# Router and expert entry of a two-block model: sums from the transposed residual, one joint program to the end, operands split by halves

## The diff under test

The norm ahead of the router is replaced: the raw residual is transposed and multiplied by the router matrix times the gain, the root of the row is multiplied in on the sums, and the shift enters as a term rbias that is made earlier. The joint block stays open to the end of the kernel. The first weight splits of the experts move ahead of and between the router's steps, xg is split by halves, the buffers are cleared by ScalarE instead of GpSimd and waited for at first use, and the gates are computed after the gather. The numbers of keep_busy matmuls change.

```diff
+        class RouterNorm(Norm):
...
+                def turned_copy(h):
...
+                    nc.scalar.copy(AT[:, 4 * h:4 * h + 4, 0:P], pb[h][:].rearrange("p (f t) -> p f t", f=4)).then_inc(columns, 1)
+                nc.scalar.activation(stat[:, 8:9], const("rms_eps"), ACT.Sqrt)
+                act.wait_ge(summed, self.sums + 2)
+                nc.scalar.activation(xn[:, 0, :], resid[:, 0, :], ACT.Square, accum_out=stat[:, 0:1]).then_inc(squares, 1)
+                act.wait_ge(squares, self.squares + 1)
+                nc.scalar.activation(stat[:, 6:7], stat[:, 0:1], ACT.Sqrt, scale=1.0 / D, bias=const("rms_eps")).then_inc(rooted, 1)
+                turned_copy(0)
+                turned_copy(1)
...
+                act.wait_ge(squares, self.squares + 4)
+                nc.scalar.activation(stat[:, 7:8], stat[:, 3:4], ACT.Sqrt, scale=1.0 / D, bias=stat[:, 5:6]).then_inc(rooted, 1)
+                for t in range(TT):
+                    act.wait_ge(normed, self.normed + t + 1)
+                    nc.scalar.activation(xn[:, t, :], resid[:, t, :], ACT.Copy, scale=stat[:, 6 + t:7 + t]).then_inc(rooted, 1)
...
+                for h in range(2):
+                    dve.wait_ge(turned, 4 * self.turns + 3 + h)
...
+            def pe(self, pe, before=0, behind=0):
+                def turn(t, h):
+                    pe.wait_ge(summed, self.sums + 2 * t + h + 1)
+                    for f in range(4):
+                        ins = nc.tensor.transpose(pb[2 * t + h][:, f * P:(f + 1) * P], resid[:, t, (4 * h + f) * P:(4 * h + f + 1) * P], ident)
+                    ins.then_inc(turned, 1)
+                def sums_of(t, h):
+                    if t == 0:
+                        pe.wait_ge(columns, 4 + h + 1)
+                    else:
+                        pe.wait_ge(at_ready[2 + h], splitting[0] - skipped[0] + 1)
+                    for k in range(4 * h, 4 * h + 4):
+                        ins = nc.tensor.matmul(pb[4][:, t * EXPERTS:(t + 1) * EXPERTS], AT[:, k, t * P:(t + 1) * P], rgain[:, k, :],
+                                               start=(k == 0), stop=(k == KT - 1))
+                    return ins
+                turn(0, 0)
+                turn(0, 1)
+                turn(1, 0)
+                sums_of(0, 0)
+                turn(1, 1)
+                sums_of(0, 1)
+                sums_of(1, 0)
+                sums_of(1, 1).then_inc(routed, 1)
...
+        def moe_lo(dve, n, j, lo=0, hi=BLK):
...
+            if hi == BLK:
+                ins.then_inc(taken, 1)
+            else:
+                dve_step.mark(ins)
...
+                        if routes:
+                            sp.dma_start(router[:], a["moe_router_2"][0].rearrange("(k p) n -> p k n", p=P)).then_inc(late_in, 16)
...
+                        if routes:
+                            pe.wait_ge(router_terms, 2)
+                            nc.tensor.matmul(pb[3][:, 0:KT * EXPERTS], const("ones"), rshift[:].rearrange("p k e -> p (k e)"),
+                                             start=True, stop=True).then_inc(router_terms, 1)
...
+                        if routes:
+                            for j in range(2):
+                                moe_hi(act, 0, j)
...
+                        if routes:
+                            dve.wait_ge(late_in, 48)
+                            for z, by in ((rgain, gain2[:, 1, 1, :]), (rshift, mods[:, 1, 3 * KT:4 * KT])):
+                                nc.vector.tensor_tensor(z[:], router[:], by.rearrange("p (k a) -> p k a", a=1).broadcast_to([P, KT, EXPERTS]),
+                                                        ALU.mult).then_inc(router_terms, 1)
...
+                        if routes:
+                            dve.wait_ge(router_terms, 3)
+                            dve_step.mark(nc.vector.reduce_sum(rbias[:], pb[3][:, 0:KT * EXPERTS].rearrange("p (k e) -> p e k", k=KT), AX))
+                            moe_lo(dve, 0, 0)
                         add_projected(dve, n1 + 4, gates[l][:, 0, :], zz)
...
-        mixer(1, norm.no, moe_first - 2, lambda: Norm(gain_of(1, 1), shift(1, 1), turns=7, parts=False))
...
+        mixer(1, norm.no, moe_first - 2, lambda: RouterNorm(None, turns=7, parts=False))
...
-                def _(pool):
...
-                    dve.wait_ge(routed, 1)
-                    L(nc.vector.tensor_copy(lg[:].rearrange("p t e -> p (t e)"), pb[0][:, 0:TT * E]))
-                    for n in range(2):
-                        s1, eq = w3[n], w3[3]
-                        L(nc.vector.reduce_max(m[:, n, :], lg[:], AX))
-                        L(tt(eq[:], lg[:], wide(m[:, n, :]), ALU.is_equal))
-                        L(ts(eq[:], eq[:], -100.0, 100.0, ALU.mult, ALU.add))
-                        L(tt(eq[:], eq[:], iota8, ALU.add))
-                        L(nc.vector.tensor_reduce(m[:, 2 + n, :], eq[:], AX, ALU.min))
-                        L(tt(s1[:], iota8, wide(m[:, 2 + n, :]), ALU.is_equal))
...
-                    L(ts(w3[4][:].rearrange("p t e -> p (t e)"), pb[1][:, 0:TT * E], 1.0, None, ALU.add))
-                    L(tt(w3[4][:], w3[4][:], w3[2][:], ALU.mult))
...
-        close_joint(stages)
...
                 if t == 0:
+                    pe.wait_ge(m_st, 1)
                     pe.wait_ge(m_oe, s * 2 + 2)
...
             def pe_pass(pe, e, n, second, span, kind):
                 if kind == "extra":
                     gather(pe, n)
-                pe.wait_ge(m_xlo, n + 1)
                 def up(name, c, bank):
                     for half in range(2):
+                        if name == "gate" and c == 0:
+                            pe.wait_ge(m_xlo, n * 2 + (half + 1))
...
-                act.wait_ge(m_xg, n * 2 + 2)
-                nc.scalar.copy(xp[0][:], xg[:]).then_inc(m_xhi, 1)
+                for half in range(2):
+                    act.wait_ge(m_xg, n * 2 + (half + 1))
+                    w = slice(4 * half, 4 * half + 4)
+                    nc.scalar.copy(xp[0][:, w, :], xg[:, w, :]).then_inc(m_xhi, 1)
...
             def dve_gathered(dve, n):
+                def low(half):
+                    dve.wait_ge(m_xhi, n * 2 + (half + 1))
+                    w = slice(4 * half, 4 * half + 4)
+                    nc.vector.tensor_tensor(xp[1][:, w, :], xg[:, w, :], xp[0][:, w, :].bitcast(F32), ALU.subtract).then_inc(m_xlo, 1)
+                low(0)
                 dve.wait_ge(m_gath, n * 2 + 2)
+                dve.wait_ge(m_xg, n * 2 + 1)
                 for k in range(4):
                     ins = nc.vector.tensor_scalar(xg[:, 4 + k, :], pb[2][:, k * P:(k + 1) * P], gain_of(1, 1)(4 + k),
                                                   shift(1, 1)(4 + k), ALU.mult, ALU.add)
                 ins.then_inc(m_xg, 1)
-                dve.wait_ge(m_xhi, n + 1)
-                nc.vector.tensor_tensor(xp[1][:], xg[:], xp[0][:].bitcast(F32), ALU.subtract).then_inc(m_xlo, 1)
+                low(1)
...
             def second_passes(eng, one_pass):
+                eng.wait_ge(m_gc, 1)
...
-                @block.gpsimd
-                def _(pool):
-                    for z in oe:
-                        pool.memset(z[:].bitcast(F32), 0.0).then_inc(m_oe, 1)
-                    pool.memset(ST[:].bitcast(F32), 0.0).then_inc(m_st, 1)
...
                 @block.tensor
                 def _(pe):
-                    keep_busy(7, 2)
+                    sel = w3[2]
+                    keep_busy(7, 3)
+                    pe.wait_ge(r_top, 1)
...
+                    nc.tensor.matmul(pb[1][:, 2 * E:3 * E], const("ones"), sel[:, 1, :], start=False, stop=True).then_inc(routed, 1)
+                    pe.wait_ge(rooted, roots_made[0])
+                    keep_busy(7, 1)
                     gather(pe, 0)
-                    keep_busy(7, 4)
-                    pe.wait_ge(m_st, 1)
+                    keep_busy(7, 1)
                     all_passes(pe, pe_pass)
...
                 @block.scalar
                 def _(act):
+                    zeros = lambda *shape: const("causal", P, 1).rearrange("p (a b) -> p a b", a=1).broadcast_to([P, *shape])
+                    moe_hi(act, 0, 2)
+                    nc.scalar.copy(yacc[:], zeros(TT, D)).then_inc(m_y, 4)
+                    act.wait_ge(r_top, 2)
+                    nc.scalar.activation(m[:, 4, :], m[:, 4, :], ACT.Exp).then_inc(r_exp, 1)
                     act_gathered(act, 0)
+                    for z in oe:
+                        nc.scalar.copy(z[:].rearrange("p (a b) -> p a b", a=2), zeros(2, D // 2)).then_inc(m_oe, 1)
+                    nc.scalar.copy(ST[:].rearrange("p (a b) -> p a b", a=2), zeros(2, P)).then_inc(m_st, 1)
                     all_passes(act, act_pass)
...
                 @block.vector
...
+                    dve.wait_ge(routed, 1)
+                    for t in range(TT):
+                        ins = stt(lg[:, t, :], pb[4][:, t * E:(t + 1) * E], stat[:, 6 + t:7 + t], rbias[:], ALU.mult, ALU.add)
+                    L(ins)
```

(159 more changed lines are left out.)

## What the kernel has to compute

```python
def moe(h, router, wg, wu, wd):
    logits = (h @ router).astype(jnp.float32)
    vals, idx = lax.top_k(logits, TOP_K)            # TOP_K = 2 of 8 experts
    w = jax.nn.softmax(vals, axis=-1)
    gates = jnp.sum(jax.nn.one_hot(idx, N_EXPERTS, dtype=jnp.float32) * w[..., None], axis=-2)
    y = jnp.zeros_like(h)
    for e in range(N_EXPERTS):
        y = y + gates[..., e:e + 1].astype(h.dtype) * swiglu(h, wg[e], wu[e], wd[e])
    return y
...
        x = x + g1 * (jnp.concatenate([lru, att], axis=-1) @ w_out[l])
        h = rmsnorm(x, ln2_g[l]) * (1.0 + sc2) + sh2
...
            f = moe(h, moe_router[j], moe_w_gate[j], moe_w_up[j], moe_w_down[j])
        x = x + g2 * f
    return rmsnorm(x, final_g)
```

## Baseline

| | before |
|---|---|
| median of 3 runs | 2156.87 us |
| the profiled execution, its own time | 2154.37 us |
| its span | 2152.5 us |
| granted TensorE clock, mean | 0.982 |
| TensorE matmuls busy | 2078.0 us (97%) |
| VectorE busy | 1736.8 us (81%) |
| ScalarE busy | 1254.3 us (58%) |
| moved by DMA | 534.09 MB, mean 248 GB/s |

### Its profile

The page is one execution under the profiler, slowest core; times in us unless marked ns, Lnnn a source line. Parts: engine busy times, 40 slices in busy tenths (PEclk is TensorE's granted clock), DMA queues, the critical chain, the costliest instruction groups (busy, mean ns, idle before and its releaser), DMA issues. The chain is left out here.

```text
span 2152.5 us, 31983 instructions
## 1 busy us (share of the span) xinstructions
PE 2078.0 (97%) x12620; PEld 1783.5 (83%) x12621; DVE 1736.8 (81%) x1989; ACT 1254.3 (58%) x1260; POOL 52.1 (2%) x87
## 2 busy tenths in 40 slices
PE   8999999998999999999999999999999999999996
PEld 7889996977789978889988868888888888888884
DVE  6758887797688878778788678888888888988886
ACT  5554445531354455753345657777777777777774
POOL 0000000000000000000000000000000000000000
PEclk9999999998799999999999999999999999999998
DMA  6347861301377644378864339898989999989894
GB/s 248 138 178 275 299 238 61 117 21 41 119 272 256 253 161 157 118 299 297 298 250 142 118 122 370 329 377 325 365 335 367 334 355 339 368 334 372 337 368 170
DMA packets 79070, 534.09 MB, mean 248 GB/s; under 512 B 11648, under 2 KB 13056, under 8 KB 15216
## 3 DMA queue, kind: packets, MB, share of 16 engines
q1 hardware_dynamic: 71440, 481.04, 60.0%
q0 software_dynamic: 7376, 51.25, 6.4%
q10 hardware_dynamic: 144, 0.26, 0.0%
HBM read 531.47 MB, written 1.05 MB: 247 GB/s over the span
## 5 line engine op out<-in xcount | busy, mean ns | idle before, releaser
L2609 DVE TENSOR_TENSOR weights_lo<-ring,weights_hi 128x2048 fp32r<-128x2048 f32 x288 | 656.4, 2290 | 92.7 <-ACT weights_hi L2603 90.7
L2603 ACT CAST weights_hi<-ring 128x2048 fp32r<-128x2048 f32 x288 | 550.7, 1916 | 157.1 <-DMA ring<-in_experts 64.8
L668 PE MATMUL bank<-acts_hi,weights_hi 128*128 128x256 f32 x1600 | 457.9, 286 | 9.6 <-DVE acts_lo L524 5.2
L373 DVE TENSOR_TENSOR weights_lo<-ring,weights_hi 128x2048 fp32r<-128x2048 f32 x162 | 370.3, 2290 | 114.2 <-ACT weights_hi L365 112.8
L365 ACT CAST weights_hi<-ring 128x2048 fp32r<-128x2048 f32 x162 | 308.9, 1909 | 249.8 <-PE bank L668 221.7
L668 PE MATMUL bank<-acts_lo,weights_hi 128*128 128x256 f32 x1600 | 452.0, 282 | 0.0
L668 PE MATMUL bank<-acts_hi,weights_lo 128*128 128x256 f32 x1600 | 451.9, 282 | 0.0
L668 PEld LDWEIGHTS bank<-acts_hi,weights_hi 128*128 128x128 f32 x1600 | 302.9, 189 | 18.9 <-issue 12.9
L2754 PE MATMUL bank<-weights_hi,xg_hi 128*128 128x512 f32 x768 | 306.7, 399 | 1.7 <-DVE xg_lo L2874 0.8
L668 PEld LDWEIGHTS bank<-acts_lo,weights_hi 128*128 128x128 f32 x1600 | 302.9, 189 | 2.6 <-issue 1.4
L668 PEld LDWEIGHTS bank<-acts_hi,weights_lo 128*128 128x128 f32 x1600 | 302.8, 189 | 0.0
(11 more groups left out here) (447 smaller groups left out, 2741.4 us busy)
## 6 DMA issues: line engine op xcount, KB each, us to landing
ring<-in_experts SPq DMA_DIRECT2D x288, 1024.0 KB, 5.5
ring<-in_dense SPq DMA_DIRECT2D x162, 1024.0 KB, 5.0
ada<-in_ada POOLq DMA_DIRECT2D x48, 1024.0 KB, 5.2
silu_c<-in_c SPq DMA_DIRECT2D x3, 512.0 KB, 6.2
resid<-in_x SPq DMA_DIRECT2D x1, 1024.0 KB, 6.7
out<-resid SPq DMA_DIRECT2D x2, 512.0 KB, 2.6
cst<-in_consts SPq DMA_DIRECT2D x1, 649.5 KB, 8.8
kh<-in_rwkv_g SPq DMA_DIRECT2D x1, 512.0 KB, 7.7
```

What stands on the lines that cost most here:

```text
L373: nc.vector.tensor_tensor(split[1][:, n % SPLITS, :], ring[:, n % RING, :], split[0][:, n % SPLITS, :].bitcast(F32), ALU.subtract).then_in ...
L668: ins = nc.tensor.matmul(bank[:, f * T:(f + 1) * T], split[w][:, m % SPLITS, k * 256 + f * P:k * 256 + (f + 1) * P], acts[x][:, k, :], sta ...
L2603: nc.scalar.copy(split[0][:, (moe_first + j) % SPLITS, :], ring[:, slot, :]).then_inc(hi_ready, 1)
L2609: nc.vector.tensor_tensor(split[1][:, at, :], ring[:, (moe_first + j) % RING, :], split[0][:, at, :].bitcast(F32), ALU.subtract).then_inc( ...
```

## Timing with the edit

New time over old: 0.9968, so close to no change.

| | before | after |
|---|---|---|
| median, 20 runs each | 2159.24 us (2154.77 to 2167.98) | 2152.03 us (2147.94 to 2159.56) |
| ratio | | 0.9968, 95% interval 0.9959 to 0.9977 |
| the profiled execution, its own time | 2154.37 us | 2152.80 us |
| its span | 2152.5 us | 2151.0 us |
| TensorE matmuls busy | 2078.0 us (97%) | 2087.0 us (97%) |

The change is worth 7.2 us by the medians (6.9 by the ratio), about half of the 13.3 us that were forecast; the range ended at 2150. Before's profiled execution happens to be a short one for its kernel, so the spans of the two traces differ by 1.5 us only.

What follows compares the result with a forecast made beforehand. The prediction took TensorE as busy throughout each expert pass, so savings ahead of it shorten the kernel: 12.2 us from the chain, plus 1.5 at the final norm, less 0.4, together 13.3, giving 2143.5 us, range 2138 to 2150.

Steps and rivals of the forecast that it cites:

- The chain of small steps: Between the last residual addition and the first expert matmul, 30.5 us of short dependent steps would shrink by 12.2 us.
- router sums, end of the additions to the filler matmuls: After the last addition only transposes, a copy and about eight sums remain, ending near 1245.3 instead of 1251.0: 5.7 us saved.
- top two: In the router, the top-two steps shrink from 15 linked operations to 11: 0.5 us saved.
- filler ahead of the counts: Before the counts, the same three fillers start earlier, with none around the transposes: 0.7 us more charged.
- counts, slot numbers, Sel, until the gather: From the fillers to the gather, 6.1 us become about 2.9, with counts, two small operations and Sel left: 3.2 us saved.
- gather until the first expert matmul: From the gather's start to the first expert matmul, working by halves takes about 5.1 us instead of 8.6: 3.5 us saved.
- a wait in the first pass: In the first expert pass the third weight split now comes late: 0.4 us taken off the gain.
- The end: At the final norm VectorE idles 3.27 us at a block boundary; 1.5 us of it counted as saved.
- What the chain loses should arrive at the end of the kernel: Behind the chain TensorE is busy for all of an expert pass, so the chain's 12.2 us should shorten the whole kernel.
- The rival named: In seven later gathers, halves make VectorE wait twice for ScalarE, losing 2.6 us per pass: 2162 us; slower by over 0.2%: 0.03.

## Review

### Why the prediction was half right

**The chain of small steps: right.** The prediction summed 12.2 us saved between the last addition to the residual and the first expert matmul. The two traces show 30.46 us before and 17.02 after, 13.4 saved. Single executions vary by more than a microsecond: in the six traces with the old chain it takes 28.8 to 30.5 us, in the two with the new one 15.4 and 17.0. By terms, forecast and measured in the first two:

| step | forecast | measured |
|---|---|---|
| router sums, end of the additions to the filler matmuls | 5.7 | 6.3 (10.28 to 4.00 us) |
| top two | 0.5 | 0.3 (3.34 to 3.08) |
| filler ahead of the counts | -0.7 | -0.3 (1.92 to 2.18) |
| counts, slot numbers, Sel, until the gather | 3.2 | 3.7 (6.34 to 2.65) |
| gather until the first expert matmul | 3.5 | 3.5 (8.58 to 5.11) |

The filler term was read from a row whose end is drawn 0.2 us behind the start of the counts (1256.37 and 1256.16). A further 0.4 us were taken off for a wait in the first pass, for the third weight split. The trace of the changed kernel shows no wait of TensorE for weights in that pass; in the changed kernel with its operands put back there is one of 0.2 us.

**The end: right.** 1.5 us were forecast from the missing block boundary; from the last down-projection matmul to the end it is 20.54 us before and 18.83 after, 1.7 less. VectorE's pause there shrank by 2.5 us (3.27 to 0.80), but the scatter ahead of it took 0.7 us longer in this trace, at a granted clock of 0.76 where it had been 1.00. That the sum came out near 1.5 is in part luck.

**"What the chain loses should arrive at the end of the kernel": this step failed.** It took the expert passes as unchanged, since TensorE is busy in all of them. But a busy TensorE has a rate of its own, and the change lowered it: the tiles that the change keeps allocated push the stationary operands of the expert matmuls 1408 bytes up, from 64 to 192 bytes past a multiple of 256, and each 512-column matmul then starts 233.3 ns after the last instead of 229.2: 14 us over 3,456 of them. The kernel thus gained 7.2 us where 13.3 were forecast. The stretch of the expert passes grew from 860.9 to 873.2 us, 12.4 us. With 13.4 and 1.7 saved, and 1.3 lost ahead of the router, that gives the 1.5 us between the two spans, within rounding. The base adds a little to the distance from the range: the forecast started from 2156.87 us, three runs, and the same kernel took 2159.24 over twenty; 7.2 us off the former would be 2149.7.

This main cause was shown from both sides. The kernel before with nothing but a gap of 1408 bytes ahead of these tiles took 233.3 ns per step, 109.1 us per pass, and 1.0028 of its time (1.0010 to 1.0045); with a gap of only 128 bytes, ahead of the matmul operands alone, 1.0042 (1.0024 to 1.0060). The changed kernel with its operands at their former bytes took 229.2 ns per step and 2144.86 us, 0.9932 of before (0.9900 to 0.9964, five runs). That is 11.7 us by the medians and 14.7 by the ratio, where 13.3 were forecast from the chain and the end.

The 1.3 us ahead of the router are that much later an end of the last addition (1241.90 against 1240.62). Their cause stays open. In the changed kernel's trace the granted clock falls to 0.76 and 0.81 between 1226 and 1234. But the unchanged kernel, profiled again, shows such a fall at the same place (0.65 and 0.93) and ends the addition at 1240.80. Over the six traces of kernels that are the same up to there, this end lies between 1240.30 and 1245.67, so 1.3 us are within what executions differ by.

The 14 us that the steps cost are not lost in full: the kernel before loses 6 to 9 us by them. The work left over in the expert passes, beyond the mean steps, was 68.9 to 73.5 us in the four traces with a short step and 64.9 to 67.2 us in the four with the long one, so 2 to 9 us come back there. A short step plausibly runs into more waits, for the weights' arrival above all: ScalarE waited 64.8 us for expert blocks in the kernel before and 19.5 us with the gap of 1408 bytes. In the changed kernel, however, that wait was 51.0 us with the long step and 51.1 with the short one, and no run takes the waits away. What absorbs the rest is not shown.

**The rival named was another and did not come.** It was that the splitting by halves makes VectorE wait twice for ScalarE in each pass. The passes did become longer, by 1.4 us on average, but the changed kernel with its operands put back has the halves too, and its passes take 108.07 us on average, against 107.92 and 108.22 in the two traces of the kernel before. VectorE's wait for ScalarE's high part of the rows did not grow but shrank, from 7.8 to 4.8 us, in seven waits each (total us, times, longest; before, then after):

```profile
DVE xg_lo L2874 <- ACT xg_hi L2823: 7.8, 7, 1.1
```

```profile
DVE xg_lo L2890 <- ACT xg_hi L2842: 4.8, 7, 0.7
```

**What stays open:** why 192 bytes past a multiple of 256 is slow, 64 faster and 128 fastest. The streamed weights stand 128 past one in all runs and were not moved, so the place alone and the place relative to the weights are not told apart. Expert operands at an exact multiple of 256 were not tried. The down projections of the dense layers ahead of the experts have theirs there, with a step of 232.3 to 232.6 ns in all eight traces; since that is another loop, it is a hint that this place is slow too, and no proof.

The Trainium skill, TensorE: Matmul & The Clock Gate, Back-to-back issue gap, gives N / 2.4 + 2.5 ns as the isolated gap between matmuls at the full clock, about 216 ns for 512 columns, and about 131 ns for a stream of weight loads and matmuls of 512 columns. These traces show 227.5 to 233.3 ns, each matmul with a weight load of its own and at a granted clock of 1.00, more than either; the measurement decides. The same page, Part 2, says: "Loading the next tile's weights doesn't steal SBUF read bandwidth from the running matmul." Here the step moves by up to 5.8 ns with the place of the operand that is loaded, so in this kernel the load is not free of effect on the matmuls. Whether they share a read, no run shows; the load itself takes 188 ns on average in all eight traces.

### What to carry to other kernels

Where TensorE is busy throughout, compare the start-to-start time of its matmuls before and after any change, not only the idle time: a change that adds small long-lived tiles moves every later tile, and here it gave back up to half of its gain by that. Look at the byte address of the matmul operands after such a change, and measure a few places. 128 bytes more per partition cost this kernel 0.4% (1.0042). 64 bytes more changed the step by 1.7 ns and the time by nothing that could be measured. Aligning to 256 is not a safe guess: the dense operands that are so aligned have a step of 232.3 to 232.6 ns. When a measured gain is smaller than the chain says, take the shift of the tiles alone into the kernel before: one line settles it.

### What the runs showed of the hardware that was not expected

Expert matmuls of 128x128 by 512 columns, each with its own weight load, at a granted clock of 1.00, start 227.5, 229.2 or 233.3 ns apart with the stationary operand 128, 64 or 192 bytes past a multiple of 256 in the partition. The step was the same at two places 1280 bytes apart with the same remainder (233.3 ns in both), and in kernels with different programs (229.2 in both with remainder 64). Matmuls of the same shape in the dense stages, with the stationary operand at remainder 0, start 232.3 to 232.6 ns apart in all eight traces.
